# A larger gather capacity for the sparse experts: 96 columns for 80

## The chip, the cores and the metric

The kernel runs on one core of a Trainium2 chip. The metric is the device time of one execution in microseconds (us). Before the change the median of three runs is 3460.3 us (3458.15 to 3461.58). TensorE (PE in the rows) multiplies, and its weight loads stand in rows of their own (PEld); VectorE is DVE, ScalarE is ACT, GpSimd is POOL, and SyncE (SP) issues the transfers that bring the weights in.

## The reference, cut to what matters

The model is two blocks of two layers each, all in float32. The last part of the second layer of the second block is a mixture of experts over 256 tokens of width 1024: a router picks two of eight experts for each token, and each expert is a gated network of width 3584.

```
logits = (t @ w_router) + b_router
top_v, top_e = lax.top_k(logits, TOP_K)          # TOP_K = 2, t is [256, 1024]
gate = softmax(top_v)
...
for each expert e, on the tokens that chose it:
    out = (silu(x @ w_gate[e]) * (x @ w_up[e])) @ w_down[e]    # 1024 -> 3584 -> 1024
    y[token] += out * gate of that token for e
```

So there are 512 pairs of token and expert, 64 for an expert on average. How many tokens an expert has depends on the data.

## The kernel before, in words

Roughly the first 2310 us are projections, attention, scans and dense feed-forward networks; the change does not reach into them. Then come the router and the experts.

**How an expert is computed.** Each expert's weights are streamed from memory through a ring of four slots (`ring`), in units: 28 units of 1 MB for gate and up (`in_moe_up`), then 16 of 896 KB for the down projection (`in_moe_down`). SP waits until a slot's unit has been used up (`unit_done`) and then issues the transfer of the unit four places on. The weights are the stationary operand of the matmuls, the tokens the moving one, so that the count of moving columns is the count of tokens.

The kernel has two ways through an expert, chosen at run time. DVE counts the tokens of every expert and compares the count with the capacity `CAP` (line 2057). An expert with more tokens than that goes the dense way: all 256 tokens pass through it (`up(e, H, T)`, `down(e, hid(T), T)`), and the weight of a token that did not choose it is zero. Any other goes the sparse way: its tokens are gathered into `CAP` columns by a matmul with a selection matrix (`gather`, line 1009), pass through the expert as `CAP` columns whatever their true number, are transposed (line 1053) and scattered back to their places by a second selection matrix (line 1062).

```
dve.tensor_scalar(many[:, :], B[5][:, 48:56], float(CAP), None, ALU.is_gt)     # L2057
...
with pe.If(dense):
    up(e, H, T)
with pe.Else():
    up(e, XG, CAP)                                                             # L1035
gather()                      # of the next expert
...
    down(e, hid(CAP), CAP)                                                     # L1045
```

**How a matmul is cut.** Where there are at most 128 moving columns, `strips` (line 646) cuts the 128 columns of a weight tile into two strips of 64, each with its own weight load and its own matmul; with more columns the tile is taken whole. Line 994 is the matmul of `up`, line 666 that of `down`. Each float32 matmul stands as two in the trace, each with a weight load. A unit of `up` is then 2 tiles x 8 x 2 strips x 2 = 64 matmuls in the sparse way, and 32 in the dense one; a unit of `down` 14 x 2 x 2 = 56. A sparse expert has 28 x 64 = 1792 matmuls in line 994 and 16 x 56 = 896 in line 666.

**What sets the order.** The order is written out by hand for each engine. In `up` TensorE waits for the unit's slot and for a free accumulation bank; ScalarE takes the gate half through Silu (line 1389) and DVE multiplies it by the other half (line 1951). In `down` ScalarE copies each result (line 1535), later the transposed ones (line 1538), and DVE adds the scattered ones into `X` (line 2092). `CAP` is also the width of the `iota` constant, of the selection matrices and of the gathered buffers `XG` and `OG`.

Of the kernel before, what the change touches and what calls it, by code (L numbers as in the profile page):

```python
# [18 lines left out]
ET = D_FE // P  # L19
EPS = 1e-6  # L20
NEG = -1e30
CAP = 80
NSLOT, SLOT = 4, 2048
DOWN_W, EDOWN_W = FT // 2 * P, ET // 2 * P
LEVELS = (0, 1, 2, 4, 8, 16, 32, 64)
# [28 lines left out]
def columns(parts):  # L54

    at, out = 0, {}
    for name, width in parts:
        out[name] = at
        at += width
    out["_end"] = at  # L60
    return out
# [3 lines left out]
                  ("cos", T), ("sin", T), ("causal_add", 2 * P), ("causal_mul", P), ("nsel", 12),  # L65
                  ("rcount", 4 * T), ("ones_row", T), ("iota", CAP), ("eps", 1)])
FIRST = columns([("c", KT * 2), ("sel", 2)])
# [12 lines left out]
def build(nc, dram, out):  # L80
# [14 lines left out]
    with ctx:  # L95
# [54 lines left out]
        def flat(ap):  # L150
            return ap.rearrange("p a b -> p (a b)")
# [272 lines left out]
        HTOK = flat(MIX[:, 0:4, :]).rearrange("p (j d) -> p j d", d=D)  # L424
        XG = flat(MIX[:, 4:6, :])[:, 0:KT * CAP].rearrange("p (k n) -> p k n", n=CAP)
        OG = flat(MIX[:, 6:8, :])[:, 0:KT * CAP].rearrange("p (k n) -> p k n", n=CAP)
        OGT = H[0:CAP, :, T:T + P]
        SEL = Y[:, 4, 0:2 * CAP].rearrange("p (j n) -> p j n", n=CAP)
        SELW = Y[:, 5, 0:2 * CAP].rearrange("p (j n) -> p j n", n=CAP)
        SELT = Y[0:CAP, 6, 0:T]  # L430
# [1925 lines left out]
```

How the kernel before makes its waits and increments, by code:

```python
            def __call__(self, ins):  # L163
                self.n += 1
                ins.then_inc(self.sem, 1)
                self.eng.wait_ge(self.sem, self.n + self.off)
# [274 lines left out]
        @block.sync  # L441
# [7 lines left out]
                def one(j, it):  # L449
                    u = u0 + j
                    sp.wait_ge(unit_done, it * NSLOT + (u - NSLOT + 1))
                    w = src.shape[-1]
                    sp.dma_start(ring[:, slot_of(u), 0:w], src[it * NSLOT + j]).then_inc(slot_full[slot_of(u)], 16)
# [20 lines left out]
                        sp.dma_start(ring[:, u, 0:w], src[u]).then_inc(slot_full[u], 16)  # L474
                    sp.dma_start(flat(X[:, :, :]), dram["xT"]).then_inc(S("x_in"), 16)
                    stream(name, NSLOT, n - NSLOT, src[NSLOT:n])
                    sp.dma_start(cst[:, :], dram["consts"]).then_inc(S("consts_in"), 16)
                    sp.dma_start(par[:, :], dram["params"]).then_inc(S("params_in"), 16)
                elif name == "moe_up":
                    with sp.Fori(0, N_EXPERTS) as e:
                        with sp.Fori(0, ET // NSLOT) as it:
                            for j in range(NSLOT):
                                u = MOE0 + j
                                sp.wait_ge(unit_done, e * PER_E + it * NSLOT + (u - NSLOT + 1))
                                sp.dma_start(ring[:, slot_of(u), :], src[e * ET + it * NSLOT + j])\
                                  .then_inc(slot_full[slot_of(u)], 16)
                        with sp.Fori(0, 16 // NSLOT) as it:
```

## Time and profile before

| | before |
|---|---|
| median of three runs | 3460.3 us (3458.15 to 3461.58) |
| the profiled execution's own time | 3458.15 us |
| its span, first to last instruction | 3456.3 us |
| mean granted TensorE clock | 0.964 |
| TensorE busy | 3286.9 us (95%) |
| weight loads busy | 2812.1 us (81%) |
| VectorE, ScalarE, GpSimd busy | 864.6, 687.8, 431.8 us |
| moved by transfers | 637.79 MB |

The busy time of TensorE is the union of matmuls that overlap in its pipeline: the mean duration of a matmul is several times the distance from one to the next. What a matmul costs in a row of many is therefore read from the length of a stretch and the count in it, not from its own duration. The rows in which the rest is read stand two sections below.

### The profile page before, as it was taken

Reading aid. Unit: us, or ns where it says so; the run is one execution under the profiler, and the core shown is the slowest. Engines: PE = TensorE matmul, PEld = TensorE weight load, DVE = VectorE, ACT = ScalarE, POOL = GpSimd, SP = SyncE. Lnnn points to the kernel's source line nnn. Section 1 sums busy time; section 2 is a strip of 40 time slices with the busy share of each in tenths; the row PEclk is TensorE's granted clock in tenths of the full one; section 3 lists DMA queues with packets and bytes.
Section 4 is the critical chain, followed back from the end, with each engine's and each line's share of the span. In section 5 each row is a group of like instructions: output and inputs, shape, how many; then the busy total and the mean of one; then the engine's idle time right before and its main releaser. Section 6 shows DMA issues by size and latency. Waiting matters only on the chain.

```text
span 3456.3 us, 81384 instructions
## 1 busy us (share of the span) xinstructions
PE 3286.9 (95%) x34930; PEld 2812.1 (81%) x34931; DVE 864.6 (25%) x1957; ACT 687.8 (20%) x1501; POOL 431.8 (12%) x393
## 2 busy tenths in 40 slices
PE   7999789999999999999999999988999999999998
PEld 5886678884587788787799887778899999988888
DVE  2324745550122321114233113130000100011001
ACT  2324132221113422112211021201111211110011
POOL 1210125550021010000057010000000000000000
PEclk9999689999999999999999999988999999999999
DMA  6546012222223244343344443237999999944477
GB/s 274 196 165 232 3 49 86 85 74 75 82 92 115 92 158 137 126 140 109 110 159 159 157 138 106 95 125 314 370 380 400 400 383 378 399 161 154 140 272 292
DMA packets 94776, 637.79 MB, mean 185 GB/s; under 512 B 10784, under 2 KB 11824, under 8 KB 38592
## 3 DMA queue, kind: packets, MB, share of 16 engines
q1 hardware_dynamic: 92048, 627.58, 48.8%
q0 software_dynamic: 2608, 8.49, 0.8%
q8 instruction: 91, 1.49, 0.2%
q14 instruction: 29, 0.24, 0.0%
HBM read 634.97 MB, written 1.05 MB: 184 GB/s over the span
## 4 chain that ended last, share of the span: by engine, by line
PE 89%; DMA 4%; DVE 3%; ACT 2%; issue 2%; POOL 0%; SPq 0%; DVEq 0%; ACTq 0%
PE bank L994 18%; PE bank L608 18%; PE bank L666 16%; PE bank L563 13%; PE bank L687 5%; PE bank L579 5%; DMA ring<-in_moe_down 3%; PE bank L954 2%; PE bank L511 2%; PE bank L537 1%; PE bank L1009 1%; PE bank L723 1%; PE bank L705 1%; PE bank L712 1%; DMA ring<-in_moe_up 1%
## 5 line engine op out<-in xcount | busy, mean ns | idle before, releaser
L666 PE MATMUL bank<-PROJ,ring 128*64 128x80 f32 (+2 forms) x7776 | 636.2, 272 | 11.9 <-DMA ring<-in_moe_down 8.8
L666 PEld LDWEIGHTS bank<-PROJ,ring 128*64 128x64 f32 (+1 forms) x7776 | 508.7, 147 | 137.6 <-issue 90.2
L994 PE MATMUL bank<-MIX,ring 128*64 128x80 f32 x12544 | 471.9, 234 | 19.8 <-issue 9.5
L994 PEld LDWEIGHTS bank<-MIX,ring 128*64 128x64 f32 x12544 | 446.6, 137 | 45.9 <-issue 38.3
L563 PE MATMUL bank<-H,ring 128*128 128x256 f32 x1856 | 408.2, 383 | 3.3 <-ACT H L1175 3.3
L563 PEld LDWEIGHTS bank<-H,ring 128*128 128x128 f32 x1856 | 355.0, 192 | 56.1 <-issue 4.7
L994 PE MATMUL bank<-H,ring 128*128 128x256 f32 x896 | 193.7, 379 | 0.0
L608 PE MATMUL bank<-H,ring 128*64 128x128 f32 (+1 forms) x1296 | 185.2, 331 | 5.5 <-ACT H L1175 4.8
L994 PEld LDWEIGHTS bank<-H,ring 128*128 128x128 f32 x896 | 170.2, 190 | 23.4 <-issue 0.3
L608 PE MATMUL bank<-MIX,ring 128*64 128x128 f32 (+1 forms) x1272 | 181.2, 321 | 0.8 <-DVE MIX L1748 0.8
L687 PE MATMUL bank<-H,ring 128*128 128x256 f32 x768 | 178.0, 389 | 3.9 <-ACT PROJ L1264 3.7
L608 PEld LDWEIGHTS bank<-H,ring 128*64 128x64 f32 (+1 forms) x1296 | 154.2, 165 | 28.5 <-ACT H L1175 7.2
L687 PEld LDWEIGHTS bank<-H,ring 128*128 128x128 f32 x768 | 147.9, 195 | 28.2 <-issue 7.7
L1951 DVE TENSOR_TENSOR PROJ<-SC,bank 128x80 f32 (+1 forms) x224 | 58.5, 261 | 443.2 <-ACT SC L1389 439.0
L608 PEld LDWEIGHTS bank<-MIX,ring 128*64 128x64 f32 (+1 forms) x1272 | 147.5, 161 | 19.2 <-issue 4.1
L579 PE MATMUL bank<-ring,H 128*128 128x256 f32 x704 | 158.8, 388 | 2.8 <-ACT PROJ L1191 1.7
L579 PEld LDWEIGHTS bank<-ring,H 128*128 128x128 f32 x704 | 136.4, 195 | 25.2 <-issue 5.7
L1389 ACT ACT_TABLE_LOAD x61 | 78.3, 1283 | 319.0 <-PE bank L994 296.4
L1389 ACT ACTIVATE SC<-bank 128x80 f32<-128x80 f32 (+1 forms) x224 | 57.2, 255 | 387.2 <-PE bank L994 386.5
L2107 POOL TENSOR_TENSOR PR<-ring 128x512 f32<-128x512 f32 x31 | 39.7, 1280 | 640.4 <-DMA ring<-in_swup 270.3
L1805 DVE SCALAR_TENSOR_TENSOR SC<-Y,par,SC 128x510 f32<-128x510 f32 x88 | 98.2, 1157 | 45.5 <-ACT SC L1238 42.5
L2092 DVE TENSOR_TENSOR X<-X,bank 128x512 f32<-128x512 f32 x28 | 19.3, 688 | 288.4 <-PE bank L1062 288.4
(345 smaller groups left out, 3440.8 us busy)
## 6 DMA issues: line engine op xcount, KB each, us to landing
ring<-in_moe_up SPq DMA_DIRECT2D x224, 1024.0 KB, 7.2
ring<-in_moe_down SPq DMA_DIRECT2D x128, 896.0 KB, 6.4
ring<-in_up SPq DMA_DIRECT2D x44, 1024.0 KB, 4.8
ring<-in_mod_b SPq DMA_DIRECT2D x40, 1024.0 KB, 5.6
ring<-in_tproj SPq DMA_DIRECT2D x32, 1024.0 KB, 4.9
ring<-in_proj SPq DMA_DIRECT2D x26, 1024.0 KB, 4.8
ring<-in_gates SPq DMA_DIRECT2D x24, 1024.0 KB, 4.8
ring<-in_down SPq DMA_DIRECT2D x32, 704.0 KB, 4.0
```

The costliest lines, as they stand in the source:

```text
L511: mm = pe.matmul(B[7][:, c:c + 1], H[:, k, c * P:(c + 1) * P], mean_d[:, 0:1], start=first and c == 0, stop=last, skip_group_check=True)
L563: mm = pe.matmul(B[(tile + t) % 4][:, 0:width], w[:, k, t * P:(t + 1) * P], src[:, k, 0:width], start=k == 0, stop=k == k_n - 1)
L579: mm = pe.matmul(B[b0 + (tile + t) % 4][:, 0:2 * P], H[:, k, t * P:(t + 1) * P], w[:, k, :], start=k == 0, stop=k == KT - 1)
L608: mm = pe.matmul(B[bank[0]][lo:lo + m, at:at + n], left[:, k, lo:lo + m], right[:, k, :], start=k == 0, stop=k == 3)
L666: mm = pe.matmul(B[bank][lo:lo + m, 0:width], w[:, k, lo:lo + m], src(s * half + k), start=s == 0 and k == 0, stop=s == 1 and k == half - 1)
L687: mm = pe.matmul(gate_bank(i)[:, 0:T], w[:, k, (i % 2) * P:(i % 2 + 1) * P], H[:, k, 0:T], start=k == 0, stop=k == KT - 1)
L954: mm = pe.matmul(B[tile % 4][:, 0:T], w[:, b, k, :], src(k), start=k == 0, stop=k == 3)
L994: mm = pe.matmul(B[(t0 + 2 * j + t) % 4][lo:lo + m, 0:n], w[:, k, t * P + lo:t * P + lo + m], src[:, k, 0:n], start=k == 0, stop=k == KT - 1)
L1389: act.activation(CONV[:, j % 2, 0, 0:width], src, ACT.Silu).then_inc(S("sw_s"), 1)
L1805: ins = dve.scalar_tensor_tensor(out=o, in0=u, scalar=col, in1=o, op0=ALU.mult, op1=ALU.add)
L1951: dve.tensor_tensor(PROJ[:, bass.ds(it * (NSLOT * width) + j * width, width)], g, up, ALU.mult)\
L2107: pool.tensor_tensor(s2, a11, a21, ALU.subtract).then_inc(S("sv_w"), 1)
```

## The change

One constant is changed, the capacity of the sparse way:

```
@@ -19,7 +19,7 @@
 ET = D_FE // P
 EPS = 1e-6
 NEG = -1e30
-CAP = 80
+CAP = 96
 NSLOT, SLOT = 4, 2048
```

An expert now goes the sparse way with up to 96 tokens, and every sparse expert is computed on 96 columns. The order of the instructions on every engine stays as it was, with the same number of them; those whose width is `CAP` are wider. On TensorE, at the first gather and the first transposes of the experts' stage (`bank` is an accumulation bank, `Y` holds the selection matrices, `MIX` the tokens, `cst` the identity; the last number is the moving columns):

```order
-L1009 MATMUL bank<-Y,MIX 128x80 x16
+L1009 MATMUL bank<-Y,MIX 128x96 x16
 L1016 ISA
 L1017 UNCONDITIONAL_BRANCH
 L1017 ISA
-L1022 MATMUL bank<-cst,Y 80x128 x2
+L1022 MATMUL bank<-cst,Y 96x128 x2
```

Nothing has moved; the gather has 96 moving columns, and the transposes of the selection matrix have 96 columns of weights and move 128 as before.

## Rows read from the trace of the kernel before

**Rows 1.** The page: engines, GB/s in 40 slices, the chain that ended last
```profile
PE 3286.9 (95%) x34930; PEld 2812.1 (81%) x34931; DVE 864.6 (25%) x1957; ACT 687.8 (20%) x1501; POOL 431.8 (12%) x393
...
GB/s 274 196 165 232 3 49 86 85 74 75 82 92 115 92 158 137 126 140 109 110 159 159 157 138 106 95 125 314 370 380 400 400 383 378 399 161 154 140 272 292
...
PE 89%; DMA 4%; DVE 3%; ACT 2%; issue 2%; POOL 0%; SPq 0%; DVEq 0%; ACTq 0%
```
**Rows 2.** Groups by form: matmuls of the experts (count, busy us, mean ns, idle before)
```profile
L994 PE MATMUL bank<-MIX,ring 128*64 128x80 f32 x12544 | 471.9, 234 | 19.8 <-issue 9.5 <-DMA ring<-in_moe_up 2.0
...
L666 PE MATMUL bank<-PROJ,ring 128*64 128x80 f32 x6272 | 235.7, 234 | 11.9 <-DMA ring<-in_moe_down 8.8 <-issue 0.8
...
L994 PE MATMUL bank<-H,ring 128*128 128x256 f32 x896 | 193.7, 379 | 0.0
```
**Rows 3.** Timeline of TensorE, experts 0, 2, 6, 7: start us, length us, count, [idle]
```profile
2347.62 15.49 PE L994 MATMUL bank<-MIX,ring 128*64 128x80 f32 x384 [4.70 <-issue]
2364.30 54.50 PE L994 MATMUL bank<-MIX,ring 128*64 128x80 f32 x1408 [1.19 <-DMA ring<-in_moe_up]
2418.74 3.80 PE L1009 MATMUL bank<-Y,MIX 128*128 128x80 f32 x32
2422.47 2.99 PE L666 MATMUL bank<-PROJ,ring 128*64 128x80 f32 x80
...
2459.30 1.07 PE L1053 MATMUL bank<-cst,MIX 128*80 128x128 f32 x8
...
2578.24 16.11 PE L994 MATMUL bank<-MIX,ring 128*64 128x80 f32 x448 [0.61 <-issue]
2594.54 52.15 PE L994 MATMUL bank<-MIX,ring 128*64 128x80 f32 x1344 [0.20 <-DMA ring<-in_moe_up]
2646.62 3.80 PE L1009 MATMUL bank<-Y,MIX 128*128 128x80 f32 x32
2650.34 10.06 PE L666 MATMUL bank<-PROJ,ring 128*64 128x80 f32 x280
2661.40 24.12 PE L666 MATMUL bank<-PROJ,ring 128*64 128x80 f32 x616 [0.99 <-DMA ring<-in_moe_down]
2685.45 1.07 PE L1053 MATMUL bank<-cst,MIX 128*80 128x128 f32 x8
2686.77 3.72 PE L1062 MATMUL bank<-Y,H 80*128 80x256 f32 x16 [0.24 <-ACT H L1538]
...
3029.75 0.38 PE L1022 MATMUL bank<-cst,Y 128*80 128x128 f32 x2
...
3031.73 193.65 PE L994 MATMUL bank<-H,ring 128*128 128x256 f32 x896
...
3325.49 0.38 PE L1022 MATMUL bank<-cst,Y 128*80 128x128 f32 x2
3327.79 68.36 PE L994 MATMUL bank<-MIX,ring 128*64 128x80 f32 x1792 [1.92 <-issue]
```
**Rows 4.** Busy time by stretch: expert 2, `up` then `down`; ends: PEclk, DMA share, GB/s
```profile
2578.30:2594.20 15.90, 15.90 (x448) 15.67 (x448) 2.40 (x11) 3.99 (x8) 0.00 (x0) 1.00 0.82 308
2594.60:2646.60 52.00, 50.86 (x1344) 47.77 (x1344) 4.99 (x21) 11.30 (x26) 0.00 (x0) 1.00 1.01 423
2650.40:2660.40 10.00, 10.00 (x281) 9.75 (x280) 0.00 (x0) 1.24 (x4) 0.00 (x0) 1.00 0.74 245
2661.40:2685.40 24.00, 23.49 (x616) 22.04 (x616) 0.00 (x0) 1.19 (x5) 0.00 (x0) 1.00 1.01 416
```
**Rows 5.** Timeline of TensorE: matmuls of 128 columns in strips of 64
```profile
1802.08 1.93 PE L608 MATMUL bank<-H,ring 128*64 128x128 f32 x32
...
1893.78 1.93 PE L608 MATMUL bank<-H,ring 128*64 128x128 f32 x32
```
**Rows 6.** Transfers in 2345 to 3027 us: count, KB each, median us to landing
```profile
ring<-in_moe_up SPq DMA_DIRECT2D x168, 1024.0 KB, 7.2
ring<-in_moe_down SPq DMA_DIRECT2D x96, 896.0 KB, 6.5
```

More of the change, by code:

```diff
@@ L21 @@
 NEG = -1e30
-CAP = 80
+CAP = 96
 NSLOT, SLOT = 4, 2048
```

## The prediction

> **What bounds the kernel now.** I read the page first. TensorE is busy for 95% of the span and holds 89% of the chain that ended last, so whatever is slower on TensorE is slower at the end, unless something else was waited for at that place. The slices say where that may be: from about 2330 us on, the stage of the experts, the transfers move mostly 370 to 400 GB/s, with a dip to 140 to 161 and a rise again at the end [rows 1]. The change acts in this stage alone, so the question is which of the two, TensorE or the transfers, sets the pace there, and by how much.
>
> The groups by form give the work: 12544 matmuls of line 994 and 6272 of line 666 have 80 moving columns, 896 of line 994 have 256 [rows 2]. One sparse expert has 1792 and 896 of the first two, so seven experts are sparse and one is dense. The timeline of TensorE shows the dense one as the seventh in order, expert 6 [rows 3].
>
> Next I looked inside one sparse expert, expert 2 [rows 3, 4]. It has two kinds of stretch. At first, when the ring was filled ahead, TensorE runs through without a wait: 448 matmuls in 16.11 us, which is (16.11 - 0.23) / 448 = 35.4 ns each (0.23 us is the length of the last one, that hangs over), with 308 GB/s moved. After that the other 1344 take from 2594.54 to 2646.62, 52.08 us or 38.8 ns each, and the transfers are at 423 GB/s with all engines busy (share 1.01). A unit of 1.049 MB at 423 GB/s takes 2.48 us, and 64 matmuls at 38.8 ns take 2.48 us: here the transfers set the pace, and TensorE could do a unit in 64 x 35.4 = 2.27 us. `down` is the same: 280 matmuls without a wait at (10.06 - 0.23) / 280 = 35.1 ns, then a wait of 0.99 us and 616 at the transfers' pace, 416 GB/s, so 0.918 MB in 2.21 us against 56 x 35.1 = 1.97 us. So about 9% of slack on TensorE stand before the change, and only what goes beyond them costs time.
>
> **What 16 more columns cost a matmul.** No row shows 96 columns. The nearest on either side are 80 and 128 in the same strips of 64. The 128 are in an earlier feed-forward network, where fifteen units of 7 x 16 = 112 matmuls lie between the two rows shown: (1893.78 - 1802.08) / 1680 = 54.6 ns each [rows 5]. So the cost lies between 35.4 (nothing added) and 54.6 ns. The line through both ends rises by 19.2 / 48 = 0.40 ns for a column. The dense expert gives the next point: 193.65 us for 896 matmuls, 216 ns, and since each takes the place of two strips, 108 ns for a strip at 256 columns; from 128 to 256 that is 0.42 ns for a column [rows 3]. The first line is flatter because 35.4 holds the small stop at each unit's border. I take 0.42: 16 columns add 6.7 ns, so 42.1 ns in `up` and 41.8 in `down`.
>
> The Trainium skill (TensorE: Matmul & The Clock Gate, section Back-to-back issue gap) has a rule that speaks against any cost: in a stream of weight loads and matmuls both set the spacing, about 81 ns at 128 columns and 131 at 512, so an estimate from that page is 0.13 ns for a column, 2 ns for 16. A unit of `up` would then be about 2.4 us, still under the transfers' 2.48, and the whole change would be free. The trace does not agree: in this kernel 48 columns cost 19 ns, three times as much.
>
> **Where that leaves a unit.** In `up` a unit becomes 64 x 42.1 = 2.69 us, over the transfers' 2.48. In `down` it becomes 56 x 41.8 = 2.34 us, over 2.21. TensorE takes over the pace everywhere in a sparse expert, the transfers wait for it, and they are asked for 390 GB/s where 423 were moved. The ring gives a transfer three units of time between the release of its slot and its use: 8.1 us in `up` and 7.0 in `down`, against 7.2 and 6.5 us to landing now, when they compete at full load [rows 6]. `up` is safe. `down` is close, since the issue comes some tenths after the release, and after the gather the stream has to start up again (the wait of 0.99 us). I leave 0.2 us an expert for it, 0 and 1.0 as the ends.
>
> **The sum.** `up` of a sparse expert now lasts 68.4 us, from its first matmul to the first of the gather (2578.24 to 2646.62 [rows 3]; the five like it are within 0.3 us, as expert 7's single row of 68.36 us shows). It becomes 1792 x 42.1 = 75.4: +7.0. `down` lasts 2685.45 - 2650.34 = 35.1 (the five like it within 0.3 us) and becomes 896 x 41.8 = 37.5: +2.4. Six experts (1 to 5 and 7) give 6 x 9.4 = 56 us.
>
> Expert 0 differs. Its `up` takes 71.1 us, of which 1.9 are lost in the first 384 matmuls (15.49 us where 384 x 35.4 + 0.2 = 13.8), at the low clock and while the stream starts, and 1.2 in a wait for the ring. I keep the first loss and expect most of the second to be covered: 75.4 + 1.9 = 77.3, so +6. Its `down` takes 2459.30 - 2422.47 = 36.8 us with several stops [rows 3]; I expect 38.4, so +1.6. With 7 x 0.2 for the ring that is 56 + 7.6 + 1.4 = 65 us.
>
> **What costs nothing.** The gather is a full weight tile of 128 columns with 80 moving: 32 matmuls in 3.80 us, 110 ns each without the last one's tail. The transposes of line 1053 move 128 columns and take about the same, (1.07 - 0.28) / 7 = 113 ns [rows 3]. So up to 128 the moving columns don't set the spacing of whole tiles, and 96 add nothing; if they did, 13.4 ns x 288 matmuls would be 3.9 us. The transposes and the scatter move 128 and 256 columns as before and only have 96 rows or weights for 80. The wider instructions of ScalarE and DVE (Silu, product, copies) lie beside matmuls: in expert 2 the two are busy for 11.30 and 4.99 of 52 us [rows 4]. What is exposed of them, the last copy of each expert, is of the order of 0.01 us. The dense expert runs 256 columns either way. The constants grow by 16 columns of some 3000, in a transfer at the start.
>
> The sum stands against the profiled execution: 3458.15 + 65 = 3523. That execution is the fastest of the three, 2.2 us under the median, so for the median I say 3525.
>
> **The rivals.**
>
> First, an expert changes its way. If the dense expert had 81 to 96 tokens it would become sparse: it lasts 3325.49 - 3029.75 = 296 us [rows 3], a sparse one after the change 75.4 + 3.7 + 37.5 + 5.8 = 122, so 173 us would go and the result would be 3525 - 173 = 3352 us, faster. For it speaks only that this is what a capacity does, and the trace cannot tell an expert's count of tokens. The reference can: on its inputs its router gives 78, 51, 41, 56, 41, 30, 161 and 54 tokens to the eight experts. Expert 6 is over 96 as over 80, in line with the trace, and no other is between. A fault here would need other inputs on the chip; 3%. It decides from a single expert on: 65 us is less than 173.
>
> Second, the transfers go on covering it. If the strips were spaced by something other than the columns, up to 38.8 ns in `up` and 39.4 in `down` (2.21 us / 56) nothing would be seen: 3460 us. For it: share 1.01 of the transfers and the loads of 64 weights, which stay. Against it: 54.6 ns at 128 columns, with the same loads. It would need a flat part between 80 and 96. 5%, mostly no change.
>
> Third, the stops stay and the columns come on top. Now each sparse `up` loses 68.4 - 63.4 = 5.0 us against its pace without waits and each `down` 35.1 - 31.4 = 3.7. If a transfer's time to landing does not follow the load but the release of the slot, TensorE would still stop at each unit, and another 8.7 x 7 = 61 us would stand: 3586 us. Against it: three units are longer than the landing time, and a unit that waits for nothing loses nothing, as the first 448 matmuls show. A third of it, in `down` alone, is more easily believed, and reaches 3550. 7% for both.
>
> **How the numbers follow.** The forecast has 85%. Around it the step at 96 may be off by 0.3 ns a matmul (18816 of them: 6 us), the ring by 0 to 7 us, and expert 0 and the run itself by 3. That gives 3515 to 3537, and holding more of the third rival is not worth the width; I say 3514 to 3539. A measurement of this kernel tells 0.2%, some 7 us, from no change. Faster: 3%, from the first rival. Same: 4%, from the second. Slower: 93%.
>
> **What would show it.** Right: the stretches of line 994 with 96 columns are 1792 in 75 to 76 us without a break; their spacing is 42 ns in the first units and later alike; the transfers in `up` fall from 423 to about 390 GB/s with a share under 1, and their time to landing falls; idle time before line 666 for the ring shrinks from 8.8 us; the dense expert and all before 2330 us are unchanged. Wrong: 896 matmuls of 256 columns gone (first rival); a pace of 2.48 us a unit at 423 GB/s (second); a spacing of 42 ns within a unit with a gap at each border (third).

## The result and the profile after

The changed kernel takes 3516.0 us in the median of four runs (3512.4 to 3519.1), against 3459.2 us before (four runs, 3457.5 to 3461.6): a ratio of 1.0164, 95% interval 1.0149 to 1.0177. That is 56.8 us slower. 3525 us was forecast, with 3514 to 3539 as the range. The profiled execution took 3511.4 us, span 3509.5, so the profiles differ by 53 us and not by 57; what follows accounts for the 53.

The page of the changed kernel: engines, GB/s in 40 slices, the chain that ended last, and the two transfers of the experts (count, KB each, median us to landing).

```profile
PE 3358.9 (96%) x34930; PEld 2919.0 (83%) x34931; DVE 868.3 (25%) x1957; ACT 692.6 (20%) x1501; POOL 432.5 (12%) x393
...
GB/s 270 192 162 229 3 48 93 86 69 82 65 112 123 96 153 138 128 121 114 127 163 151 143 142 108 112 128 369 377 354 350 368 378 351 369 158 151 141 278 267
...
PE 93%; DVE 2%; ACT 2%; issue 2%; DMA 1%; POOL 0%; SPq 0%; DVEq 0%; ACTq 0%
...
ring<-in_moe_up SPq DMA_DIRECT2D x224, 1024.0 KB, 4.9
ring<-in_moe_down SPq DMA_DIRECT2D x128, 896.0 KB, 6.0
```

Against [rows 1] the transfers have gone from 4% of the chain to 1% and TensorE from 89% to 93%, and the stage moves 350 to 378 GB/s where it moved up to 400. A unit of `up` now lands 4.9 us after its issue, not 7.2 [rows 6], well within the three units (7.9 us) that the ring leaves it.

The groups by form in the experts' stage, which answer to [rows 2], and TensorE's timeline for experts 0 and 2, which answers to [rows 3]:

```profile
L994 PE MATMUL bank<-MIX,ring 128*64 128x96 f32 x12544 | 521.3, 247 | 7.8 <-issue 7.8
...
L666 PE MATMUL bank<-PROJ,ring 128*64 128x96 f32 x6272 | 262.7, 246 | 1.1 <-DMA ring<-in_moe_down 1.0
...
L994 PE MATMUL bank<-H,ring 128*128 128x256 f32 x896 | 193.7, 379 | 0.0
```

```profile
2346.14 76.40 PE L994 MATMUL bank<-MIX,ring 128*64 128x96 f32 x1792 [2.91 <-issue]
2422.47 3.81 PE L1009 MATMUL bank<-Y,MIX 128*128 128x96 f32 x32
2426.21 18.86 PE L666 MATMUL bank<-PROJ,ring 128*64 128x96 f32 x448
2445.53 18.78 PE L666 MATMUL bank<-PROJ,ring 128*64 128x96 f32 x448 [0.47 <-DMA ring<-in_moe_down]
2464.24 1.08 PE L1053 MATMUL bank<-cst,MIX 128*96 128x128 f32 x8
...
2591.20 74.14 PE L994 MATMUL bank<-MIX,ring 128*64 128x96 f32 x1792 [0.61 <-issue]
2665.27 3.81 PE L1009 MATMUL bank<-Y,MIX 128*128 128x96 f32 x32
2669.01 18.73 PE L666 MATMUL bank<-PROJ,ring 128*64 128x96 f32 x448
2687.99 18.77 PE L666 MATMUL bank<-PROJ,ring 128*64 128x96 f32 x448 [0.25 <-DMA ring<-in_moe_down]
2706.70 1.08 PE L1053 MATMUL bank<-cst,MIX 128*96 128x128 f32 x8
```

The counts are the same, so no expert changed its way. All 1792 matmuls of `up` stand in one row now: there is no break over 0.15 us in it. It lasts 2665.27 - 2591.20 = 74.07 us, and to a hundredth the same in experts 1 to 5 and 7. Before it was 68.4. `down` lasts 37.7 us against 35.1, with one wait of 0.25 us for the ring where there was one of 0.99. The gather takes 3.81 us against 3.80.

Busy time by stretch in expert 2 of the changed kernel (`up`, first part and rest), with the granted clock, the transfers' share and GB/s at the ends, against [rows 4]:

```profile
2591.30:2607.30 16.00, 16.00 (x390) 16.00 (x392) 2.24 (x10) 3.82 (x7) 0.00 (x0) 1.00 0.76 288
2607.30:2665.20 57.90, 57.90 (x1408) 57.85 (x1404) 5.59 (x22) 11.94 (x27) 0.00 (x0) 1.00 1.00 392
```

Before, the rest of `up` ran at the transfers' 423 GB/s; now it runs at 392, with TensorE busy for the whole 57.90 us. A unit lasts 64 x 41.3 ns = 2.64 us in both parts. The transfers' share, though, is 1.00 at 392 GB/s as it was 1.01 at 423: by itself it does not tell whether the transfers set the pace. What tells it is whether TensorE waits.

The whole of the 53 us, from the rows of both traces: `up` of the seven sparse experts 520.8 - 481.7 = +39.1, `down` 263.3 - 247.2 = +16.1, expert 0 starts 1.5 us earlier (2346.14 for 2347.62), and the final norm ends 0.7 us sooner after the last expert. The rest of the program adds 0.2 us. The earlier start and the sooner end are not shown to come from the change: in the traces of all the kernels here expert 0 starts between 2346.1 and 2349.8 us, and the part behind the last `down` takes 20.8 to 23.5.

Expert 0 is slower than the others at its start. In both traces the granted clock of TensorE rises from 0.50 (1.2 GHz) to 1.00 (2.4 GHz) at 2350.8 us, while the engine is at work on this expert's first matmuls. The first 4 us of its `up` after the change (the clock is the third figure from the end):

```profile
2346.00:2350.00 4.00, 3.87 (x48) 3.87 (x50) 0.00 (x0) 0.00 (x0) 0.00 (x0) 0.50 0.02 4
```

Its first unit takes 4.95 us and each later one 2.64; before the change the first took 3.76.

### The profile page after: what moved, and what is told of

It is laid out like the page before. It is cut to its first block, busy times and chain, and to the rows that moved or that the text cites. A ratio compares the mean times of both kernels' runs of the same rounds, so it can differ in the third digit from the quotient of the medians.

```text
span 3509.5 us, 81384 instructions
## 1 busy us (share of the span) xinstructions
PE 3358.9 (96%) x34930; PEld 2919.0 (83%) x34931; DVE 868.3 (25%) x1957; ACT 692.6 (20%) x1501; POOL 432.5 (12%) x393
## 4 chain that ended last, share of the span: by engine, by line
PE 93%; DVE 2%; ACT 2%; issue 2%; DMA 1%; POOL 0%; SPq 0%; DVEq 0%; ACTq 0%
PE bank L994 20%; PE bank L666 18%; PE bank L608 18%; PE bank L563 12%; PE bank L687 5%; PE bank L579 5%; PE bank L954 2%; PE bank L511 2%; PE bank L537 1%; PE bank L723 1%; PE bank L1009 1%; PE bank L705 1%; PE bank L712 1%; PE bank L1062 1%; ACT H L1175 1%
## 5 line engine op out<-in xcount | busy, mean ns | idle before, releaser
L666 PE MATMUL bank<-PROJ,ring 128*64 128x96 f32 (+2 forms) x7776 | 663.1, 282 | 1.1 <-DMA ring<-in_moe_down 1.0
L666 PEld LDWEIGHTS bank<-PROJ,ring 128*64 128x64 f32 (+1 forms) x7776 | 545.4, 147 | 116.8 <-issue 84.7
L994 PE MATMUL bank<-MIX,ring 128*64 128x96 f32 x12544 | 521.3, 247 | 7.8 <-issue 7.8
L994 PEld LDWEIGHTS bank<-MIX,ring 128*64 128x64 f32 x12544 | 520.0, 137 | 9.7 <-issue 9.7
L1951 DVE TENSOR_TENSOR PROJ<-SC,bank 128x96 f32 (+1 forms) x224 | 61.6, 275 | 477.4 <-ACT SC L1389 473.2
L1389 ACT ACTIVATE SC<-bank 128x96 f32<-128x96 f32 (+1 forms) x224 | 60.0, 268 | 415.2 <-PE bank L994 414.6
```

Of the source, the lines that this page charges most:

```text
L666: mm = pe.matmul(B[bank][lo:lo + m, 0:width], w[:, k, lo:lo + m], src(s * half + k), start=s == 0 and k == 0, stop=s == 1 and k == half - 1)
L994: mm = pe.matmul(B[(t0 + 2 * j + t) % 4][lo:lo + m, 0:n], w[:, k, t * P + lo:t * P + lo + m], src[:, k, 0:n], start=k == 0, stop=k == KT - 1)
L1389: act.activation(CONV[:, j % 2, 0, 0:width], src, ACT.Silu).then_inc(S("sw_s"), 1)
L1951: dve.tensor_tensor(PROJ[:, bass.ds(it * (NSLOT * width) + j * width, width)], g, up, ALU.mult)\
```

## The experiments

**The moving columns of two lines, or the rest of the change too.** The changed kernel, with the matmuls of lines 994 (first pair of lines) and 666 (second pair) back at 80 columns in sparse experts and all else at 96:

```
-mm = pe.matmul(B[...][lo:lo + m, 0:n], w[...], src[:, k, 0:n], ...)
+mm = pe.matmul(B[...][lo:lo + m, 0:(80 if n == CAP else n)], w[...], src[:, k, 0:(80 if n == CAP else n)], ...)
...
-down(e, hid(CAP), CAP)
+down(e, lambda i: PROJ[:, i * CAP:i * CAP + 80], 80)
```

> The changed kernel (capacity 96) with the matmuls of a sparse expert in up and down on the first 80 columns; selection, gather, evictions, transposes and scatter stay at 96. No expert has between 79 and 96 tokens, so every token is still computed. Theory (all of the 57 us are the moving columns of these two lines): as before the change, 3459 to 3462 us. Rival (the wider gather, evictions or transposes have a part): as much above 3459 as their part, up to 10 us.

Measured: 3459.9 us, 1.0003 of before (0.9994 to 1.0012). Selection, gather, evictions, transposes and scatter at 96 cost nothing that can be measured, at most some 4 us by the interval. The 57 us are the moving columns of lines 994 and 666.

**Half of the columns.**

```
-CAP = 80
+CAP = 88
```

> Capacity 88, half of the change. Theory (the transfers' pace covers TensorE up to some 38.8 ns a matmul, columns cost 0.417 ns each beyond it): 34.7 + 8 x 0.417 = 38.0 ns, a unit of up in 2.43 us under the transfers' 2.48, a unit of down in 2.13 under 2.21, so next to nothing is added: 3459 to 3468 us. Rival (every column costs the same wherever it is added, half of the measured 57 us): 3487 us.

Measured: 3471.8 us, 1.0036 of before (1.0022 to 1.0050), +12.7 us. The rival with 28 us falls, but the theory's range of 3459 to 3468 was missed too. TensorE's timeline for expert 2 and the stretches of its `up`:

```profile
2580.51 69.23 PE L994 MATMUL bank<-MIX,ring 128*64 128x88 f32 x1792 [0.59 <-issue]
2649.67 3.81 PE L1009 MATMUL bank<-Y,MIX 128*128 128x88 f32 x32
2653.40 10.97 PE L666 MATMUL bank<-PROJ,ring 128*64 128x88 f32 x280
2665.46 11.06 PE L666 MATMUL bank<-PROJ,ring 128*64 128x88 f32 x280 [1.08 <-DMA ring<-in_moe_down]
```

```profile
2580.70:2596.00 15.30, 15.30 (x408) 15.30 (x407) 2.25 (x11) 4.03 (x8) 0.00 (x0) 1.00 0.80 303
2597.00:2649.50 52.50, 52.50 (x1364) 52.15 (x1360) 5.17 (x21) 11.54 (x26) 0.00 (x0) 1.00 1.01 419
```

The rest of `up` is at 419 GB/s, and from the twelfth unit on one takes 2.49 us where TensorE by itself needs 2.43: still the transfers' pace, so the cover exists, and it holds up to 88. But it exists only there. In the first stretch the weights lie in the ring already, the transfers move 303 GB/s, and TensorE runs at its own pace: a unit takes 2.43 us for 2.27, so that the added columns are paid at once. The first 280 matmuls of `down` take 10.97 us for 10.06 [rows 3], and then a wait of 1.08 follows as one of 0.99 did. In sum `up` grew by 0.8 us in expert 2 (69.16 for 68.38, the differences of the rows' starts), and over seven experts by 6.9, `down` by 7.6. I had priced the slack as if it lay in every unit; at 80 columns it lies in 1344 of 1792 matmuls of `up` and in 616 of 896 of `down`.

The starts of the units in both traces show where `up` grows. Counted from its first matmul, capacity 88 is 0.8 us behind capacity 80 after five units in experts 1 to 5. From the twelfth unit on the distance changes by less than 0.1 us, and the last unit starts 0.5 to 1.0 us late. It adds 0.2 of its own, since no transfer is waited for behind it. So the units that wait add nothing. Expert 7 has one more wait, of 0.7 us.

**Are these first units the cause?** An experiment was meant to test it too: the first 8 units of `up` and of `down` put back to 80 columns:

```
-with pe.Fori(0, ET // NSLOT) as it:
+for first, last, cols in ((0, 2, min(n, 80)), (2, ET // NSLOT, n)) if n == CAP else ((0, ET // NSLOT, n),):
+    with pe.Fori(first, last) as it:          # up; the same in down, with (0, 2) and (2, 4)
```

> Capacity 88, with the first 8 units of up and the first 8 of down of each sparse expert on 80 columns (enough for every token here) and the other 20 and 8 on 88. Theory (capacity 88 cost 12.7 us because the first units, whose weights lie in the ring already, run at TensorE's pace, while the later ones wait for the transfers and hide 8 columns): 3459 to 3463 us. Rival (8 more columns cost something in every unit): 20 of 28 and 8 of 16 units keep their part, so some 8 us of the 12.7 stay, 3467 us.

Measured: 3544.4 us, 1.0247 of before: much slower than either theory, and no answer to the question. The loop body now stands twice in the program. TensorE's timeline at the change from expert 0 to expert 1:

```profile
2464.87 3.72 PE L1064 MATMUL bank<-Y,H 88*128 88x256 f32 x16 [0.24 <-ACT H L1540]
2472.19 0.63 PE L1024 MATMUL bank<-cst,Y 128*88 128x128 f32 x2 [3.60 <-issue]
2476.28 10.64 PE L994 MATMUL bank<-MIX,ring 128*64 128x80 f32 x234 [3.46 <-issue]
2487.96 15.26 PE L994 MATMUL bank<-MIX,ring 128*64 128x80 f32 x406 [1.04 <-issue]
```

and the instruction queue on the pages of this kernel and then of capacity 88 alone:

```profile
q8 instruction: 170, 2.79, 0.3%
```

```profile
q8 instruction: 91, 1.49, 0.2%
```

There are stops of 1.04 to 3.60 us that wait for nothing that the profile shows, at a point that had none of this size before, and 1.3 MB more of instructions are fetched. Before the matmuls of `up` and `down` and before the transpose of the selection matrix such stops sum to 63.7 us, against 14.2 at capacity 88 alone: 50 of the 73 us between the two. I read it as the code of the experts' loop being fetched anew in every turn; the profile shows the fetches and the stops, not that one is the other, so the cause of the 73 us stays open.

That the first units explain the 12.7 us rests on the stretches and the units' starts above, and not on an experiment of its own. By the count they should cost 7 x 448 x 2.6 ns = 8.2 us in `up` and 7 x 280 x 2.9 ns = 5.7 in `down`, 14 in all. Measured were 6.9 and 7.6: the sum agrees better than its parts, and in `down` a part of the growth lies behind the first units.

**The transfers out of the way.** Both capacities, with half of each weight unit moved, so that half of the experts' weights is left out:

```
-sp.dma_start(ring[:, slot_of(u), :], src[e * ET + it * NSLOT + j])
+sp.dma_start(ring[:, slot_of(u), 0:SLOT // 2], src[e * ET + it * NSLOT + j][:, 0:SLOT // 2])
```

and the same with `EDOWN_W // 2` for `down`.

> The kernel before (capacity 80), with only the first half of each row of the experts' weight units transferred; the other half of a slot keeps what lay there, so this half of the weights is left out. All instructions of the compute engines stay. Theory: TensorE alone sets the pace, 35.4 ns in up and 35.1 in down, and some 9 us go from each sparse expert: 3396 us. Rival (the stops at the units' borders come from the waits or the loop and not from the transfers' rate): 3459 us as before.

> The changed kernel (capacity 96) with the same halved transfers of the experts' weights, half of the weights left out. Theory: TensorE already sets the pace, only the last 1.0 us of waits for the ring and a little of down go: 3510 to 3516 us. Rival (the transfers still cost something at each unit): as much below 3516 as they cost, up to 30 us.

Measured: capacity 80 at 3400.8 us (0.9827 of before, 0.9812 to 0.9842), capacity 96 at 3510.4 us (1.0144, 1.0128 to 1.0159). TensorE's timeline, expert 1 of the first and then of the second:

```profile
2455.81 63.75 PE L994 MATMUL bank<-MIX,ring 128*64 128x80 f32 x1792 [0.61 <-issue]
2519.49 3.80 PE L1009 MATMUL bank<-Y,MIX 128*128 128x80 f32 x32
2523.22 31.72 PE L666 MATMUL bank<-PROJ,ring 128*64 128x80 f32 x896
```

```profile
2472.15 74.14 PE L994 MATMUL bank<-MIX,ring 128*64 128x96 f32 x1792 [0.56 <-issue]
2546.22 3.81 PE L1009 MATMUL bank<-Y,MIX 128*128 128x96 f32 x32
2549.97 37.29 PE L666 MATMUL bank<-PROJ,ring 128*64 128x96 f32 x896
```

At 80 columns `up` falls from 68.4 to 63.7 us and `down` from 35.1 to 31.7 once the transfers are fast enough: 58 us of the kernel before are waits for them. (3396 us was expected, from 63.4 and 31.4.) At 96 `up` is 74.14 us in length as it was with full transfers, and `down` of the seven experts falls by 2.8 us, from 263.3 to 260.5. The medians differ by 5.6 us; that is more than these rows explain, and of the two profiled executions the halved one is even 1.2 us longer, as its first expert starts 3.6 us later. Without the cover, 16 columns would cost 3510.4 - 3400.8 = 110 us; the transfers hid about half of it. The third rival is out with this as well: the stops at the units' borders come from the transfers' rate, and go with it.

**Fewer columns.** The kernel before, with the matmuls on 64 columns, so that an expert's tokens from the 65th on are left out there:

```
+NARROW = 64
...
-mm = pe.matmul(B[...][lo:lo + m, 0:n], w[...], src[:, k, 0:n], ...)
+mm = pe.matmul(B[...][lo:lo + m, 0:min(n, NARROW) if n == CAP else n], w[...], src[:, k, 0:min(n, NARROW) if n == CAP else n], ...)
...
-down(e, hid(CAP), CAP)
+down(e, lambda i: PROJ[:, i * CAP:i * CAP + NARROW], NARROW)
```

> The kernel before (capacity 80), with the matmuls of sparse experts in up and down on the first 64 of the 80 columns; the last 16 columns' tokens are left out there, everything else is as wide as before. Theory: the transfers set the pace, units stay at 2.48 and 2.21 us and TensorE only waits longer: 3452 to 3460 us. Rival (columns cost 0.417 ns each whatever the number): 16 x 0.417 x 18816 matmuls = 125 us less, 3334 us.

Measured: 3452.9 us, 0.9986 of before (0.9976 to 0.9995): 6 us for 16 columns less, where 16 more cost 57. The timeline of expert 2 (its lines are one number higher):

```profile
2577.05 3.95 PE L995 MATMUL bank<-MIX,ring 128*64 128x64 f32 x128 [0.59 <-issue]
2581.28 6.01 PE L995 MATMUL bank<-MIX,ring 128*64 128x64 f32 x192 [0.28 <-DVE PROJ L1952]
2588.66 2.08 PE L995 MATMUL bank<-MIX,ring 128*64 128x64 f32 x64 [1.38 <-DMA ring<-in_moe_up]
2591.09 2.09 PE L995 MATMUL bank<-MIX,ring 128*64 128x64 f32 x64 [0.35 <-DMA ring<-in_moe_up]
2593.59 2.09 PE L995 MATMUL bank<-MIX,ring 128*64 128x64 f32 x64 [0.41 <-DMA ring<-in_moe_up]
2596.15 2.09 PE L995 MATMUL bank<-MIX,ring 128*64 128x64 f32 x64 [0.47 <-DMA ring<-in_moe_up]
```

A unit's matmuls take 2.09 us and the next unit starts 2.43 to 2.56 us after the last, the transfers' pace of before. The sixth unit starts 11.61 us after the first; before it was 11.4. So what the first five gain, their stops and the wait of 1.38 us take back.

**More columns.**

```
-CAP = 80
+CAP = 128
```

> Capacity 128. Theory (from 96 on TensorE sets the pace, 0.417 ns for a column and matmul): 32 more columns than the changed kernel, 13.3 ns x 18816 matmuls = 251 us: 3767 us. Rival (the 54.6 ns of another feed-forward stage do not hold here, or banks and ScalarE come in between): off by more than 10 us.

Measured: 3763.0 us, 1.0878 of before (1.0860 to 1.0896), 4 us under the 3767 of the theory. Expert 1:

```profile
2505.66 98.04 PE L994 MATMUL bank<-MIX,ring 128*64 128x128 f32 x1792 [0.61 <-issue]
2603.62 3.84 PE L1009 MATMUL bank<-Y,MIX 128*128 128x128 f32 x32
2607.39 49.13 PE L666 MATMUL bank<-PROJ,ring 128*64 128x128 f32 x896
```

97.96 us for 1792 matmuls are 54.7 ns, as the other feed-forward stage had shown [rows 5]. From 96 columns it is (97.96 - 74.07) / 1792 / 32 = 0.417 ns for a column. Even a whole-tile gather of 128 columns takes only 3.84 us.

**The other way through an expert.**

```
-CAP = 80
+CAP = 72
```

> Capacity 72, under the 78 tokens that the reference's router gives expert 0. Theory (an expert over the capacity goes the dense way): expert 0 lasts 296 us in place of about 113 to 116, and the other sparse ones stay at the transfers' pace: 3459 + 182 = 3641 us, and 1792 matmuls of line 994 have 256 columns in place of 896. Rival (the counts on the chip are others than the reference's): 3459 us, no second dense expert.

Measured: 3639.5 us, 1.0524 of before (1.0506 to 1.0541). Groups by form in the experts' stage:

```profile
L994 PE MATMUL bank<-H,ring 128*128 128x256 f32 x1792 | 390.2, 381 | 0.0
L994 PE MATMUL bank<-MIX,ring 128*64 128x72 f32 x10752 | 372.3, 228 | 42.8 <-DMA ring<-in_moe_up 36.2 <-issue 5.8
```

Two dense experts now, as the reference's counts say (78 tokens of expert 0). The mechanism of the prediction's first rival is real, at about 180 us an expert (182 expected); it was the counts that excluded it.

**What stopped TensorE at 80 columns and not at 96.** The step from one matmul to the next had been put at 42.1 ns for 96 columns and was 41.3. In the trace of capacity 80 with half transfers, where no transfer disturbs, TensorE stops at every fourth unit for a product of DVE. One such place (TensorE's third unit starts at 2565.30), with ScalarE and DVE in order of time:

```profile
2563.33 1.28 ACT L1389 ACT_TABLE_LOAD   x1 [6.71 <-PE bank L994]
...
2564.62 0.24 ACT L1389 ACTIVATE SC<-bank 128x80 f32<-128x80 f32 x1
2565.01 0.24 DVE L1951 TENSOR_TENSOR PROJ<-SC,bank 128x80 f32 x1 [3.25 <-ACT SC L1389]
```

The loop of four units begins with a table load of 1.28 us on ScalarE, so the first unit's product ends at 2565.25, and TensorE needs its bank for the unit after next, 2.2 us after the first was done: about 0.1 us too early. After the change the same place in expert 2 reads:

```profile
2594.24 1.28 ACT L1389 ACT_TABLE_LOAD   x1 [7.15 <-PE bank L994]
...
2595.93 0.26 DVE L1951 TENSOR_TENSOR PROJ<-SC,bank 128x96 f32 x1 [3.66 <-ACT SC L1389]
```

The product ends at 2596.19 and TensorE's third unit starts at 2596.53, on time. The test leaves the Silu, and with it the table load, out:

```
-act.activation(CONV[:, j % 2, 0, 0:width], src, ACT.Silu)
+act.activation(CONV[:, j % 2, 0, 0:width], src, ACT.Copy if width == CAP else ACT.Silu)
```

> As the run with capacity 80 and halved transfers (half of the weights left out), and besides that ScalarE's Silu of sparse experts is replaced by a copy, so that the activation is left out and no table load of 1.28 us stands in each turn of the loop. It tests what stops TensorE for some 0.15 us in every fourth unit at 80 columns and not at 96, 0.8 ns a matmul that the prediction had too much. Theory (the table load makes the product late, and the bank is freed late): 49 stops of 0.15 us go, 7 us less than with the table load, 3389 us if that one is at 3396. Rival (the stop is the loop's own): no difference.

Measured: 3393.8 us against 3400.8 with the Silu, 7.0 less, as expected. The two were measured beside different sets of runs of the kernel before, and the intervals of their ratios (0.9792 to 0.9825 and 0.9812 to 0.9842) overlap; what is clear is the shorter `up` of every sparse expert. Expert 1:

```profile
2454.83 62.74 PE L994 MATMUL bank<-MIX,ring 128*64 128x80 f32 x1792 [0.57 <-issue]
2517.49 3.80 PE L1009 MATMUL bank<-Y,MIX 128*128 128x80 f32 x32
```

`up` takes 62.66 us in place of 63.68. The stop is the table load, 1.0 us an expert or 0.57 ns a matmul. At 96 columns a unit lasts 2.64 us and the product comes in time; at 88, with 2.43 us, the matmuls of the first units already follow each other without that stop.

## Why the prediction came out as it did, step by step

- **What bounds the stage.** Transfers in most units of a sparse expert, TensorE in those that find the ring full: right, and shown by the halved transfers. That TensorE takes over everywhere in `up` at 96 was right too (one row of 1792 matmuls, landing time down). The slack was called about 9%; by the prediction's own rows it was 9% in `up` and 12% in `down` (2.21 us for 1.97), but nothing in the sum rests on it.
- **The step at 96 columns.** Mis-sized: 42.1 ns were used, 41.3 measured. The base of 35.4 ns held the table load's stop, 0.57 ns, and a smaller one at every fourth border of units, where the loop turns, and I carried both over to a width at which they are gone. What holds up the smaller one was not tested. The prediction had seen that 35.4 holds a stop and still added to it; counted down from the other end of its line, 54.6 - 32 x 0.417 = 41.3 ns would have come out. The 0.8 ns too much make 1.4 us in each sparse `up`, some 9 of the 12 us by which the sum of 65 lay over the 53 of the profiles. The slope of 0.42 was right: 0.417. The Trainium skill (TensorE: Matmul & The Clock Gate, section Back-to-back issue gap) gives N/2.4 + 2.5 ns for the gap of an isolated matmul at the full clock. An estimate from that page, with N taken as twice the columns, is 82.5 ns for a pair of strips at 96, or 41.3 each; the trace agrees, though this is a stream. That a column counts twice is read from the 216 ns for 256 columns. The page's rule for streams, weighed in the prediction, does not hold for this one: its 0.13 ns for a column stands against 0.417.
- **`up`, +42 in six experts and +6 in expert 0.** Measured +33.9 and +5.2, for the reason above. In expert 0 the loss in the first 384 matmuls is 1.7 us by the prediction's own working (15.49 - 13.8), not 1.9; after the change the first unit lost 2.3.
- **`down`, +14.4 and +1.6, and 1.4 for the ring.** Measured +16.1 in all, where these make 17.4. Waits of 0.24 to 0.47 us for the ring remained in three of seven experts, 1.0 us in sum; against halved transfers the ring costs 2.8 us. That is more than the 1.4 allowed and within the 0 to 7; the step, 37.2 us for 896 matmuls or 41.5 ns, was 0.3 ns less than 41.8.
- **What costs nothing.** Right: 3459.9 us with the columns of the two lines put back. The gather is unchanged to 0.01 us, and to 0.04 at 128.
- **The start and the end.** Not in the sum: 2.2 us less, in stops at the first expert and in the norm behind the last. Both vary by more than their part of it from trace to trace, so that they helped to bring the profiles' 53 under 65 is not shown to be the change's doing.
- **The rivals.** An expert changing its way: excluded by the counts. Its price of 173 us, against 96 columns, was not measured; against 80 columns, with capacity 72, it was about 180 where 182 was expected. Full cover by the transfers: wrong at 96, but at 88 most of the step is covered. Stops that stay: they went.
- **The signs.** One row of 1792 matmuls without a break, a step that is the same in early and late units, 392 GB/s, a shorter time to landing and an unchanged dense expert all came. The row lasts 74.1 us and not 75 to 76, by the step. A share of the transfers under 1 did not come: in all but the first units of `up` it is 1.00.

## What to carry to other kernels

Where a stage streams weights at the rate that the transfers allow, a wider matmul is free only up to the point where its unit takes as long as the unit's transfer, and only in the units that really wait; units whose weights lie ready paid from the first column here. Read both paces from one trace: the stretch right after a pause (ring full) gives the engine's, the rest gives the transfers'. Judge by TensorE's waits and not by the transfers' share, which was 1.01 where they set the pace and 1.00 where they did not. Before a measured step is carried to another width, look for what stops inside it, since a stop that comes from a fixed latency elsewhere disappears when the step grows.

## What was not expected of the hardware

- Writing the bodies of two loops twice on TensorE, with no more work in them, cost 73 us over capacity 88 with single loops (3544.4 against 3471.8), with two stops of some 3.5 us at the change of experts shown above, others of about 1 us within an expert, and 170 instruction packets in place of 91.
- A table load of 1.28 us on ScalarE, every fourth unit, is seen by TensorE when a unit lasts 2.27 us and not when it lasts 2.43 or 2.64.
- Transfers at 392 GB/s that TensorE does not wait for show a share of 1.00, as those at 423 GB/s that hold it up show 1.01; with half of the bytes, 197 GB/s, it is 0.62.
- A whole tile with 128 columns of weights takes 3.80 us for 32 matmuls at 80 moving columns, 3.81 at 96 and 3.84 at 128; in strips of 64 the same columns are 34.97 (without Silu), 41.3 and 54.7 ns.
